# Splitting the sample-state products of the state-space groups and moving the group outputs into the next group's first gate unit

**Trace summary.** The page is one execution under the profiler, slowest core; times in us unless marked ns, Lnnn a source line. Parts: engine busy times, 40 slices in busy tenths (PEclk is TensorE's granted clock), DMA queues, the critical chain, the costliest instruction groups (busy, mean ns, idle before and its releaser), DMA issues.

```text
span 1400.5 us, 19544 instructions
## 1 busy us (share of the span) xinstructions
PE 1275.6 (91%) x7946; PEld 745.4 (53%) x7946; DVE 570.8 (41%) x1304; ACT 284.8 (20%) x532; POOL 52.9 (4%) x43
## 2 busy tenths in 40 slices
PE   5988999988799999998699989999998889999995
PEld 2665677755444445543366646556565444444442
DVE  1534664453432333222444455776402513322333
ACT  2433223220211000000323232234100310000001
POOL 0000000000000000000000031231000000000000
PEclk9999999998999999999899989999999899999997
DMA  9503113589079999994531655324703499999950
GB/s 391 225 0 139 62 62 121 192 340 380 16 303 419 419 418 416 396 388 160 215 123 58 240 190 188 130 93 154 306 11 120 181 419 419 418 419 410 389 228 39
DMA packets 53133, 335.99 MB, mean 240 GB/s; under 512 B 5184, under 2 KB 5696, under 8 KB 15536
## 3 DMA queue, kind: packets, MB, share of 16 engines
q1 hardware_dynamic: 51664, 323.32, 57.5%
q0 software_dynamic: 1376, 11.36, 2.1%
HBM read 318.70 MB, written 15.96 MB: 239 GB/s over the span
## 4 chain that ended last, share of the span: by engine, by line
PE 82%; DVE 6%; issue 3%; DMA 3%; ACT 2%; POOL 2%; SPq 1%; DVEq 0%; ACTq 0%
PE bank L1294 24%; PE bank L699 24%; PE bank L1268 6%; PE bank L1327 5%; PE bank L1219 5%; PE bank L776 2%; PE bank L716 2%; DMA pool<-w_ada_in 2%; PE bank L1164 1%; DMA pool<-moe_w_up_in 1%; POOL pool L644 1%; PE bank L1148 1%; PE bank L747 1%; POOL pool L642 1%; DVE rs L1856 1%
## 5 line engine op out<-in xcount | busy, mean ns | idle before, releaser
L699 PE MATMUL bank<-h,pool 128*128 128x320 f32 x1280 | 368.7, 446 | 11.0 <-ACT pool L1531 3.3
L1294 PE MATMUL bank<-pool 128*32 128x512 f32 (+1 forms) x2304 | 340.8, 594 | 13.9 <-PE bank L1294 6.4
L699 PEld LDWEIGHTS bank<-h,pool 128*128 128x128 f32 x1280 | 245.9, 195 | 127.6 <-issue 28.3
L1294 PEld LDWEIGHTS bank<-pool 128*32 128x32 f32 (+1 forms) x2304 | 106.7, 118 | 228.0 <-issue 214.8
L1327 PE MATMUL bank<-pool 128*128 128x320 f32 x256 | 80.4, 461 | 18.7 <-issue 12.0
L1268 PE MATMUL bank<-pool 128*128 128x128 f32 (+1 forms) x768 | 91.5, 276 | 2.5 <-issue 2.5
L1268 PEld LDWEIGHTS bank<-pool 128*128 128x128 f32 (+1 forms) x768 | 88.1, 190 | 4.7 <-issue 2.7
L1327 PEld LDWEIGHTS bank<-pool 128*128 128x128 f32 x256 | 48.7, 200 | 61.9 <-issue 47.6
L2416 DVE SCALAR_TENSOR_TENSOR x<-bank,mod,x 128x256 f32<-128x256 f32 x64 | 30.6, 479 | 115.5 <-PE bank L1327 115.5
L2416 DVE SCALAR_TENSOR_TENSOR x<-bank,pool,x 128x256 f32<-128x256 f32 x64 | 30.6, 479 | 113.0 <-PE bank L1327 113.0
L1219 PE MATMUL bank<-pool 128*128 128x320 f32 x256 | 69.3, 433 | 0.3 <-PE bank L1219 0.3
(11 more groups left out here) (405 smaller groups left out, 1225.3 us busy)
## 6 DMA issues: line engine op xcount, KB each, us to landing
pool<-moe_w_gate_in SPq DMA_DIRECT2D x64, 1024.0 KB, 12.8
pool<-moe_w_up_in SPq DMA_DIRECT2D x64, 1024.0 KB, 15.3
pool<-moe_w_down_in SPq DMA_DIRECT2D x64, 1024.0 KB, 10.7
pool<-w_ada_in SPq DMA_DIRECT2D x48, 1024.0 KB, 8.3
pool<-ssd_w_in_in SPq DMA_DIRECT2D x20, 1024.0 KB, 9.9
pool<-ab_w_in_in SPq DMA_DIRECT2D x16, 1024.0 KB, 22.4
pool<-ssd_state_in SPq DMA_DIRECT2D x4, 2048.0 KB, 11.6
ssd_s_out<-pool SPq DMA_DIRECT2D x4, 2048.0 KB, 8.9
```

The costliest lines, as they stand in the source:

```text
L699: mm = pe.matmul(b[:, 0:T], ws[kk // 4][:, kk % 4, mt * P:(mt + 1) * P], rhs[:, kk * T:(kk + 1) * T], start=(kk == 0), stop=(kk == nk - 1))
L1294: mm = pe.matmul(b[at:at + w_, :], lhs(kk0 + kk)[:, at:at + w_], ws[e][:, o_:o_ + BANK], start=(first and kk == 0), stop=(last and kk == p ...
```

**Starting point.**

| | before |
|---|---|
| device time, median of 3 runs | 1401.5 us (1397.86 to 1405.87) |
| the profiled execution | 1402.32 us, of which the traced span is 1400.5 us |
| PE busy | 1275.6 us, 91% of the span |
| DVE busy | 570.8 us, 41% |
| ACT busy | 284.8 us, 20% |
| share of the chain that ended last: PE | 82% |
| mean granted PE clock | 0.962 of full speed |

**Reference program.**

```python
def _ssd_scan(x, dt, a, bm, cm, s0):
    def step(s, inp):
        xc, dtc, bc, cc = inp
        cum = jnp.cumsum(dtc * a, axis=1)
        seg = jnp.exp(jnp.where(incl, cum[:, :, None] - cum[:, None, :], -jnp.inf))
        cb = jnp.einsum('btgn,bsgn->btsg', cc, bc)
        y = jnp.einsum('btsgr,bsgrp->btgrp', cb[..., None] * seg * dtc[:, None], xc)
        y = y + jnp.einsum('btgn,bgrpn->btgrp', cc, s) * jnp.exp(cum)[..., None]
        x_end = xc * (jnp.exp(cum[:, -1:] - cum) * dtc)[..., None]
        s = jnp.exp(cum[:, -1])[..., None, None] * s + jnp.einsum('bsgn,bsgrp->bgrpn', bc, x_end)
        return s, y
...
def _mixer_ssd(h, p, i, s_ssd, conv_ssd):
    z, xbc, dt_pre = _split(h @ p['ssd_w_in'][i], (SSD_DINNER, SSD_CONV_DIM, SSD_HEADS))
    ...
    y = y + p['ssd_d'][i].astype(f32).reshape(SSD_GROUPS, SSD_HPG, 1) * xs
    y = y.reshape(b, length, SSD_DINNER) * jax.nn.silu(z.astype(f32))
    y = _rmsnorm(...)          # over each group's 512 features
    out = y.astype(h.dtype) @ p['ssd_w_out'][i]
```

**Modification.** PE's `states` of a group is cut in two functions. The prompt's products stay behind unit u + 2. The eight sample-state products become two calls of `sample_states`, of four products each: the first is issued in the middle of unit u + 3 (between its fourth and fifth product, while the unit's bank for ACT is half accumulated), the second behind unit u + 3. A new table, `amid`, does this in `projections`. `outputs_of` of groups 0 to 2 moves from behind unit u + 3 to the middle of the next group's first unit, u + 4. For group 3, which has no next unit, it is issued between the two conditioning products after unit 39. No instruction is added or removed on any engine, and the streams of DVE, ACT, POOL and SP are as before.

```diff
--- before.py
+++ after.py
@@ -689,7 +689,7 @@
             def from_act():
                 pe.wait_ge(pe_from_act, n.up(pe_from_act))
 
-            def projections(rhs, nk, groups, bank, full, between={}, after={}):
+            def projections(rhs, nk, groups, bank, full, between={}, after={}, amid={}):
 
                 for _g in range(groups):
                     ws = [next_slot().rearrange("p (k n) -> p k n", n=BANK) for _ in range(nk // 4)]
@@ -700,6 +700,9 @@
                                            rhs[:, kk * T:(kk + 1) * T], start=(kk == 0), stop=(kk == nk - 1))
                             if mt == 3 and kk % 4 == 3 and kk < nk - 1:
                                 mm.then_inc(weights_used, 1)
+                            if kk == 3:
+                                for stage in amid.get(4 * _g + mt, []):
+                                    stage()
                         mm.then_inc(full, 1)
                         if mt == 3:
                             slot_read(full)
@@ -1157,9 +1160,10 @@
                     pe.matmul(bank_for_dve()[:, :], BTOK[:, P:2 * P], XEND[:, BANK:2 * BANK], start=True, stop=True).then_inc(dve_full, 1)
                     pe.wait_ge(first_state_kept, gi + 1)
                     pe.matmul(bank_for_dve()[:, :], CO1[:, (SX + SG + gi) * T + P:(SX + SG + gi) * T + PROMPT], S0, start=True, stop=True).then_inc(dve_full, 1)
+
+                def sample_states(gi, a_):
                     pe.wait_ge(masked_ready, gi + 1)
-                    for i in range(SEQS):
-                        a_, tile = divmod(i, 4)
+                    for tile in range(STRIPS):
                         rows_ = slice(tile * STRIP, (tile + 1) * STRIP)
                         pe.matmul(bank_for_dve()[:, :], BM[rows_, a_ * P:(a_ + 1) * P], XEND[rows_, 2 * BANK:3 * BANK],
                                   start=True, stop=True).then_inc(dve_full, 1)
@@ -1181,10 +1185,13 @@
                             mm = pe.matmul(b[rows_, PROMPT:T], xh(2, 2 * j + o, C), es[:, 2 * j + o, :], start=False, stop=True)
                         mm.then_inc(dve_full, 1)
 
-                after = {7: [decay_sums_of_tiles]}
+                after, amid = {7: [decay_sums_of_tiles]}, {}
 
                 def at_unit(u, stage, *args):
                     after.setdefault(u, []).append(lambda: stage(*args))
+
+                def amid_unit(u, stage, *args):
+                    amid.setdefault(u, []).append(lambda: stage(*args))
 
                 for u in COND_BETWEEN:
                     at_unit(u, cond_product)
@@ -1199,9 +1206,16 @@
                     at_unit(u + 1, distances_of_heads, 2 * gi + 1)
                     at_unit(u + 1, first_state, gi)
                     at_unit(u + 2, states, gi)
-                    at_unit(u + 3, outputs_of, gi)
-                projections(h, DK, 10, bank_for_act, act_full, {}, after)
-                conditioning(COND_LAST)
+                    amid_unit(u + 3, sample_states, gi, 0)
+                    at_unit(u + 3, sample_states, gi, 1)
+                    if gi + 1 < SG:
+                        amid_unit(u + 4, outputs_of, gi)
+                projections(h, DK, 10, bank_for_act, act_full, {}, after, amid)
+                cond_product()
+                outputs_of(SG - 1)
+                cond_product()
+                cond_turn()
+                cond_turn()
                 norm_of_group(SG - 1)
 
             def ssd_output():
```

**Outcome.** The edit saved 0.86% of the run time.

The change takes 1390.99 us (median of 8 runs, 1387.62 to 1394.71) against 1404.13 us before in the same comparison: a ratio of 0.9914, 95% interval 0.9896 to 0.9933. By the ratio that is 12.1 us less (the two medians differ by 13.1); the profiled execution has 1391.52 us against 1402.32, 10.80 less, with a span of 1389.8 us. The forecast was 13.8 us less, 1388.5 us.

A forecast was written before the change was run, and what follows sets the result against it. PE bounds the kernel, going at DVE's pace in the sample-state products. Savings of 2.33, 2.67, 5.89 and 2.90 us in groups 0 to 3 sum to 13.79: 1402.3 - 13.8 = 1388.5 us, range 1384 to 1397.

The forecast's parts named there:

- First and second four: Group's two calls of four sample-state products, half a unit apart: 1.15 us each, no bank wait; 0.41 us before second.
- Outputs: Outputs amid the next unit wait 0.15 us for the last addition; outputs and a whole unit still take 8.96 us.
- What comes next: DVE's gating of a group's outputs ends 0.34 us before DVE begins the next reads, covered by half a unit.
- The clock: Stretches of groups 2 and 3: falls of granted clock (1.00 to 0.50) go with DVE's pace, saving 4.90 us.
- rival 1: Stretches' work is saved, but clock falls come elsewhere: 1393.4 us, 1396.7 with edges at highest price; chance 0.20.
- Rival 3: Slower: the clock falls in every new stretch, two places per group, 3.22 us each, giving 1414 us; chance 0.06.
- the 5.17 us: Group 3, behind the outputs: DVE's gating (3.80 us) and ACT's squares (1.27 us) with 0.1 us for handovers.
- New edges: PE's eight additional changes of product shape: priced at nothing, at most 0.41 us each, 3.3 us in all.
- Output weights: Output projection's first weights, loaded behind the last states' store: should land in time; late ones lose 4.8 us; chance 0.05.

The follow-up runs named there:

- e1: The change's halved sample-state products, but each group's outputs stay behind the fourth unit, right behind the second four products; ratio 1.0017 to the kernel before.
- e2: The change's move of the outputs, but all eight sample-state products in one stretch behind the third unit; ratio 1.0025 to the kernel before.
- e3: The change, but all eight sample-state products together in the middle of the fourth unit; ratio 1.0014 to the kernel before.
- e5: The change, but the eight sample-state products issued one by one between the products of the fourth unit; ratio 1.0100 to the kernel before.
- e4: The change, but outputs of groups 0 to 2 behind the next group's first unit, directly ahead of its sample reads; ratio 0.9884 to the kernel before.
- e7: The change, with both conditioning products ahead of the last outputs and the last group's norm product behind the output projection's first block; ratio 0.9909 to the kernel before.
- e9: e7, with the output projection's first two loads issued ahead of the store of the last group's states; ratio 0.9899 to the kernel before.
- e6: e1, with four PE products that nobody reads in place of the wait before each group's outputs; ratio 0.9921 to the kernel before.
- e11: e6 unaltered, run once more beside the change on one chip; ratio 0.9950 to the kernel before, median 1397.17 us.
- e8: e7, with DVE in group 0 scaling the sample states behind the decays instead of ahead; ratio 0.9912 to the kernel before.
- e10: e9, with e8's order on DVE in group 0; ratio 0.9887 to the kernel before, 1386.25 us.

**Why the prediction held.**

*First and second four.* Right: 1.07 us against 1.15, no wait in the first, and in the second 0.30 us, where the view names DVE and not the end of the unit's products; half a unit and this wait take 2.72 us (893.94 to 896.66) where I had 2.29 + 0.41. e1, e2 and e3 each keep a part of the change and give nothing, so it takes half a unit behind each four, and e5 shows that the four have to stay together.

*Outputs.* 0.27 us of waiting against 0.15: DVE's four additions take 2.48 us against 2.44 and start 0.06 behind the second four, and PE's outputs start 0.15 behind their end (897.79 + 2.48 = 900.27, against 900.42), a handover that I had left out; the half unit that covers them took 0.13 longer (2.42), which takes as much off the wait. In group 3 the conditioning product doesn't cover them: PE's wait there is 0.77 us, of which I had 0.33. That (0.44) and the norm's 2.51 us (2.26 forecast), less 0.18 by which the way to the end of the second four fell under my price (7.11 for 7.29), and 0.05 more for the gating and the squares leave the 0.55 us by which group 3 falls short, within rounding. With 0.22 in each of the other groups they are the 1.2 us that the sum was too high.

*What comes next.* Right in time (0.48 us in hand against 0.34), too strict as a rule: e4 spends the cover and loses 0.55 us a group.

*The clock.* The step that was least certain, and right for the two falls it named: both are gone. From the first stretch to the output projection the granted clock is 1.00 where it was 0.97; ahead of that it is 0.96 and behind it 0.97 in both profiles, so the falls didn't move elsewhere, and rival 1 doesn't hold. In the kernels that keep eight products at DVE's pace (before, e2, e3) a fall began in or right behind 6 of 12 such stretches. In the change's four stretches, with two fours each, there is none in both its profiles, and none in e4's, e7's and e9's groups 0 to 2. That the pace brought the falls is argued from these counts; e6 shows it only for the plain wait in e1. How much of the 12.1 us the clock is can be read in two ways: in the profiled execution before, 4.90 us; between e1 and e11, about 9 us, but e1 had a fall in every group and the kernel before in two. Rival 3 happened in e1, where the wait left over was 2.62 us; the waits of 0.27 and 0.30 us in the change bring none. But rival 3's list of waits left (0.41 and 0.15 us) misses the longest, the 1.87 us for ACT's squares in group 3, which stands in the sum as part of the 5.17 us. e2, e3, e4 and e5 have the same code there, and in all four profiles the clock fell; in the change's two (waits of 1.87 and 1.95 us) it didn't. That group 3 kept 1.00 was to that extent luck, worth 1.02 us of its stretch by e4.

*New edges.* I priced them at nothing, and that term was too small. In e5 a pair takes 1.79 us; in a stream of like products the unit's product takes 0.54 ((888.90 - 884.60) / 8 in the change, a unit to the prompt's first product) and one of 512 columns on the whole array 0.86 (888.90 to 889.76 there, from that product to the second). I estimate the remaining 0.39 us as two changes of shape, about 0.2 each; eight new ones would be 1.6 us. The rule on drains in the Trainium skill, "TensorEngine Tiling (Array Packing)", Key Properties, agrees with e5's rows as far as a change of shape costs something (the 0.39 us a pair). In the change a part of it lies inside the 1.07 us of each four, which I had taken as 1.15, and a part shows: outputs and the unit that they now cut in two take 9.24 us (897.73 to 907.24, less the 0.27 of waiting) where the sum has 8.96. These 0.28 and the 0.12 more of waiting, less the 0.18, are the 0.22 us of a group.

*Output weights.* Right that they don't stand in the way of the change, and right that they are next: e7 meets them, e9 removes them.

**What to carry to other kernels.**

Where a burst of products fills the banks faster than another engine empties them, cut it to as many products as there are banks, and put work of PE that needs none of these banks between the parts and behind the last one; cutting only the burst (e1), or moving only what comes behind it (e2), moves the wait and no more. Read the granted clock in the stretch too: here half of the bursts at DVE's pace were followed by a fall, and even useless products in place of a wait saved 0.7%. After such a gain look at what the faster engine meets next: here it was a load that stood behind a store in SP's queue.

**What I had not expected of the hardware.**

A fall doesn't need a long wait. In e3 the longest wait that the view shows ahead of group 1's fall is 0.86 us, and the clock was down by 901 us; in e1 a single wait of 2.62 us had a fall in or right behind it in four of four groups; in e8 and e10 one followed a wait of 1.42 us. Nor does the length of a wait decide it here: ahead of the last norm, 1.94 and 1.95 us had a fall in or right behind them in e2 to e5, and 1.87 and 1.95 us none in the change's two profiles; in group 0, PE's 3.06 us of waiting for POOL had one in most profiles, but not in e6's and e9's. One sample-state product of 32 rows, between products of another shape, takes as long (1.05 us) as four side by side (1.07 us). And POOL's step of 64 x 256 took 4.79 us beside DVE's 5.04 us product of two tensors, and 0.61 us without it.
